# Summing the squares of six norms on GpSimd before the product with the ones

**Trace summary.** How to read it: one execution, slowest core, us unless ns; L and a number is a source line. 1 busy time by engine, 2 the same in 40 slices (tenths; PEclk the granted TensorE clock), 3 DMA queues, 4 the chain that set the end, 5 groups by cost and what they waited for, 6 DMA issues and landing times.

```text
span 2201.5 us, 53357 instructions
## 1 busy us (share of the span) xinstructions
PE 2126.1 (97%) x24524; PEld 1537.2 (70%) x24524; DVE 733.9 (33%) x1610; ACT 415.4 (19%) x871; POOL 25.3 (1%) x49
## 2 busy tenths in 40 slices
PE   6999999999999999999999999999999999999987
PEld 4766667768999976676677666766666566666655
DVE  4343454535766443543454421010101010000113
ACT  2411442111000023213522111011111011011112
POOL 0000000000000000000000000000000000000000
PEclk9999999999999999999999999999999999999999
DMA  6222222233334443122222328989898988989850
GB/s 246 96 78 79 87 88 80 92 124 131 135 134 151 138 148 126 68 80 88 96 71 98 115 96 317 393 308 387 320 365 338 353 343 341 354 322 382 318 224 24
DMA packets 64326, 425.68 MB, mean 193 GB/s; under 512 B 7648, under 2 KB 9952, under 8 KB 20192
## 3 DMA queue, kind: packets, MB, share of 16 engines
q1 hardware_dynamic: 59936, 408.58, 50.1%
q0 software_dynamic: 3472, 12.89, 1.5%
q10 hardware_dynamic: 688, 0.72, 0.1%
HBM read 414.58 MB, written 7.58 MB: 192 GB/s over the span
## 4 chain that ended last, share of the span: by engine, by line
PE 92%; DVE 4%; ACT 1%; issue 1%; DMA 1%; POOL 0%; DVEq 0%; SPq 0%; ACTq 0%
PE PJ L606 27%; PE Q L1190 17%; PE Q L1123 7%; PE Q L1218 6%; PE Q L1219 5%; PE PJ L1123 5%; PE Q L1191 4%; PE PJ L725 3%; PE Q L618 2%; PE Q L1167 2%; PE Q L1236 2%; PE Q L591 1%; PE Q L631 1%; PE Q L613 1%; PE PJ L1199 1%
## 5 line engine op out<-in xcount | busy, mean ns | idle before, releaser
L606 PE MATMUL PJ<-u,ring 128*128 128x320 f32 x2112 | 599.3, 438 | 11.4 <-ACT mix L1451 6.8
L606 PEld LDWEIGHTS PJ<-u,ring 128*128 128x128 f32 x2112 | 398.3, 191 | 184.0 <-issue 19.4
L1190 PE MATMUL Q<-ring,mix 128*32 128x256 f32 (+1 forms) x4224 | 289.9, 361 | 1.1 <-ACT mix L1676 0.9
L1191 PE MATMUL Q<-mix 128*32 128x256 f32 (+1 forms) x1344 | 281.0, 362 | 0.0
L1190 PEld LDWEIGHTS Q<-ring,mix 128*32 128x32 f32 x4224 | 170.2, 110 | 73.8 <-issue 9.2
L2428 DVE TENSOR_TENSOR mix<-mix,Q 128x256 f32<-128x256 f32 (+1 forms) x72 | 28.7, 399 | 576.4 <-PE Q L1191 351.1
L1191 PE MATMUL Q<-ring,mix 128*32 128x256 f32 (+1 forms) x960 | 197.7, 361 | 0.0
L1190 PE MATMUL Q<-mix 128*32 128x256 f32 (+1 forms) x2688 | 189.5, 363 | 0.0
L1191 PEld LDWEIGHTS Q<-mix 128*32 128x32 f32 x1344 | 142.9, 109 | 11.0
L1190 PEld LDWEIGHTS Q<-mix 128*32 128x32 f32 x2688 | 107.5, 109 | 59.6 <-issue 9.1
L1218 PE MATMUL Q<-mix 128*32 128x256 f32 x1728 | 129.7, 379 | 0.0
(11 more groups left out here) (459 smaller groups left out, 2773.5 us busy)
## 6 DMA issues: line engine op xcount, KB each, us to landing
ring<-in_slabs_dram SPq DMA_DIRECT2D x122, 1024.0 KB, 4.9
ring<-in_xslabs_dram SPq DMA_DIRECT2D x110, 1024.0 KB, 7.2
mix<-in_xslabs_dram SPq DMA_DIRECT2D x106, 1024.0 KB, 7.3
ring<-in_xslabs_dram SPq DMA_DIRECT2D x38, 768.0 KB, 5.6
mix<-in_xslabs_dram SPq DMA_DIRECT2D x26, 768.0 KB, 6.1
sts<-in_st_ssd_dram POOLq DMA_DIRECT2D x2, 1024.0 KB, 8.8
out_ssd_s_dram<-sts POOLq DMA_DIRECT2D x2, 1024.0 KB, 4.1
cst<-in_cst_dram SPq DMA_DIRECT2D x1, 1678.0 KB, 14.8
```

What stands on the lines that cost most here:

```text
L606: last = mmul(out, w[:, k - k0, j * 128:(j + 1) * 128], rhs[:, k, :], start=(start and k == k0), stop=(stop and k == k1 - 1))
L1190: mmul(out[TW * t:TW * t + TW, :], xg[:, k, TW * t:TW * t + TW], wa[:, k, :], start=(k == 0), stop=(k == KT - 1))
L1191: last = mmul(out[3 * TW:, :], xg[:, k, TW * a:TW * a + TW], wb[:, k, :], start=(k == 0), stop=(k == KT - 1))
```

**Timings so far.**

- time, median of 3 runs: 2204.55 us (2203.76 to 2207.89)
- span of the profiled execution: 2201.5 us
- PE busy: 2126.1 us (97%)
- DVE busy: 733.9 us (33%)
- ACT busy: 415.4 us (19%)
- POOL busy: 25.3 us (1%), 49 instructions, all DMA issues
- chain that ended last: PE 92%, DVE 4%, ACT 1%, issue 1%, DMA 1%

**Computes.**

```python
def rmsnorm(x, g):
    xf = x.astype(F32)
    y = xf * lax.rsqrt(jnp.mean(xf * xf, axis=-1, keepdims=True) + EPS)
    return (y * g.astype(F32)).astype(x.dtype)
...
    for l in range(DEPTH):
        ...
        mix, new = mixer_block(rmsnorm(h, prm['g_mix'][l]), st, wl, lb_all[l])
        h = h + mix
        u = rmsnorm(h, prm['g_ffn'][l])
        j = l // 2
        if l % 2 == 0:
            h = h + swiglu(u, prm['w_ff_gate'][j], prm['w_ff_up'][j], prm['w_ff_down'][j])
        else:
            h = h + moe_swiglu(u, prm['w_router'][j], prm['w_ex_gate'][j], prm['w_ex_up'][j], prm['w_ex_down'][j])
        pg = jax.nn.sigmoid(rmsnorm(h, prm['g_ple'][l]) @ prm['w_ple_gate'][l])
        h = h + pg * (p[l] @ prm['w_ple'][l])
        ...
    y = rmsnorm(h, prm['g_final'])
```

**Modification.** GpSimd adds the squares of tiles 1 to 5, one after the other, onto the square of tile 0, in norms 1 to 6. TensorE then multiplies three tiles with the ones in place of eight: the sum, tile 6 and tile 7. The product of the sum stands where that of tile 5 stood. Norm 0 is as before.

```diff
--- before.py
+++ after.py
@@ -271,6 +271,8 @@
         norm_act = Steps(sem("norm_act"), " ".join(f"sq{i}" for i in range(KT)) + " root")
         norm_pe = Steps(sem("norm_pe"), "ss")
         norm_dve = Steps(sem("norm_dve"), "rstd " + " ".join(f"u{i}" for i in range(KT // 2)))
+        sq_sum = sem("sq_sum")
+        N_SUM = 6
         setup_dve = Steps(sem("setup_dve"), "max sub sum rcp sm lb one")
         setup_act = Steps(sem("setup_act"), "exp")
         proj_pe, proj_ev = sem("proj_pe"), sem("proj_ev")
@@ -520,6 +522,14 @@
 
         @block.gpsimd
         def _(pool):
+            def square_sum(k):
+
+                for i in range(1, N_SUM):
+                    pool.wait_ge(*norm_act.at(k, f"sq{i}"))
+                    if i > 1:
+                        pool.wait_ge(sq_sum, (N_SUM - 1) * (k - 1) + i - 1)
+                    nc.gpsimd.tensor_tensor(sqh[:, 0, :], sqh[:, 0, :], sqh[:, i, :], ALU.add).then_inc(sq_sum, 1)
+
             for l in range(DEPTH):
                 if l:
 
@@ -569,6 +579,9 @@
 
                 pool.wait_ge(*ml_dve.at(l, "br"))
                 pool.dma_start(pt, pT[l]).then_inc(ple_in, 16)
+                square_sum(3 * l + 1)
+                square_sum(3 * l + 2)
+                square_sum(3 * l + 3)
             pool.wait_ge(out_sem, 16 * N_OUTS[0])
 
         N_CONSTS = 16
@@ -585,6 +598,12 @@
 
             def norm_tile(k, i):
 
+                if k and i < N_SUM - 1:
+                    return
+                if k and i == N_SUM - 1:
+                    pe.wait_ge(sq_sum, (N_SUM - 1) * k)
+                    mmul(Q0[:, 0, 0:T], ONES, sqh[:, 0, :], start=True, stop=False)
+                    return
                 pe.wait_ge(*norm_act.at(k, f"sq{i}"))
                 if k == 0 and i == 0:
                     pe.wait_ge(ones_in, 16)
```

**Effect.** The kernel now needs 0.62% less time.

| | before | after |
|---|---|---|
| median | 2204.55 us (2203.76 to 2211.80, 5 runs) | 2191.94 us (2190.78 to 2196.80, 5 runs) |
| ratio, 95% interval | | 0.9938 (0.9923 to 0.9953) |
| profiled execution: its own time, span | span 2201.5 us | 2191.94 us, span 2189.8 us |
| mean granted TensorE clock | 0.993 | 0.991 |

The account below looks back on a forecast made before the run. TensorE was taken to set the end where the change acts; 13.5 us from five streamed norms and likeliest 1 us from the exposed norm made 14.5 us less, 2190 us predicted, 8 times in 10 between 2185 and 2197.

Parts of the forecast that it names:

- A product: In five streamed norms, a norm tile of two matmuls costs TensorE 0.54 us; five dropped per norm give 13.5 us less.
- The adds: In the five streamed norms, GpSimd's adds should hide behind a 4.31 us tile of other work, costing nothing.
- the norm behind the experts: Sixth norm, exposed as all eight squares come at once: 4 us won to 1 us lost, likeliest 1 us won.
- The sum, 14.5 us: Over the six norms: 13.5 us from five streamed norms and likeliest 1 us from the exposed one, 14.5 us less.
- The way to a slower kernel: A GpSimd add of about 5 us: exposed norm loses some 18 us, about 2212 us in all; slower 0.03.

**Why the prediction was right, and what it left out.**

The prediction was 2190 us, with 2185 to 2197 us as its range; 2191.94 us was measured, 12.6 us less than before where 14.5 us less was forecast.

The main cause: TensorE's instruction stream sets the time in five of the six norms, and each ones-product that left the stream made it 0.54 us shorter. The distance between two projection tiles went from 4.85 to 4.31 us, and each of these norms became 2.69 or 2.70 us shorter, 13.5 us together. With the same five products left out and no adds at all, the four such norms ahead of the experts shrank by the same 2.69 us each; with three tiles summed in place of six, two products fewer, by 1.07 to 1.08 us; with the adds made beside all eight products, by nothing, and the whole time stayed the same (ratio 0.9995, 0.9980 to 1.0009).

Step by step:

- A product was priced at 0.54 us, from the chain of waits. That held. Its two instructions last 0.43 us each in the trace, and by these durations 60 of them would be 25.9 us; matmuls overlap, so the distance between neighbours is the price. Leaving the products out without adds gave 16.5 us (12.8 to 21.4), not 25.9.
- The adds were said to hide where a 4.31 us tile of other work lies between tile 5's square and its use. That held: in the whole trace TensorE waited once for an add, 1.55 us, in the norm behind the experts. The norm inside the down projection of layer 0 was counted among these streams without a row of its own; it shrank by the same 2.69 us.
- For the norm behind the experts, where all squares come at once, 1 us less was forecast within a span of 4 us less to 1 us more, with a GpSimd add bounded by 0.49 and 1.47 us. It became 0.89 us shorter, 10.12 to 9.23 us. With the products left out and no adds it took 7.41 us, so the five products were worth 2.71 us here too, and the adds cost 1.82 us, the only place where a cost of theirs is seen. One undisturbed add took 0.86 us, five chained ones 5.27 us, and TensorE got the sum 6.2 us behind the first square. The bounds held; that the figure picked inside them came within 0.1 us is luck, as no row had priced an add.
- The sum, 14.5 us, held for the six norms: 14.35 us less in the pair of traces. What it left out is that the rest of the kernel doesn't hold still. Between the two profiled executions 2.65 us came back outside the norms, in places where TensorE's clock fell to half in one of them and not in the other: four such places with the change and two without it, each worth 1.55 to 1.7 us. Thirteen runs of the unchanged kernel spread from 2202.22 us at a mean clock of 0.993 to 2214.87 us at 0.987. So the 1.9 us between 14.5 and 12.6 is within what one and the same program does, and is no sign of a wrong price.
- The way to a slower kernel, an add of about 5 us, was far off: the longest add lasted 2.54 us, in a norm where nothing waited for it.

The Trainium skill's GPSIMD Engine Reference (section 3.1) measures a GpSimd add of two f32 inputs of 2,048 columns at 1.96 times VectorE's. The trace is a little below: 0.864 us at the median against 0.491 us on VectorE for 128x320, 1.76 times.

**What to carry to other kernels.**

Where one engine's stream sets the time, price an instruction by the distance that it puts between its neighbours in the chain of waits, not by its own duration: here 0.54 us for two matmuls that last 0.43 us each. Work handed to an idle engine is free where other work lies between its last input and its use, and can cost time where all its inputs come at once, as in the norm behind the experts: 1.82 us there, as only a part of the 5.27 us of chained adds hid behind other products. Compare traces stage by stage: with and without the adds, four stages agreed to 0.01 us, while whole runs of one program differed by 12.65 us. Look at the granted clock of a stage as well: where TensorE worked at half speed for longer, it cost the norm behind the experts 1.6 us in one execution and 0.55 us in another, by estimates from the traces.

**What the runs showed of the hardware.**

A GpSimd add and some VectorE instructions don't run side by side. VectorE's adds of two SBUF inputs into h (each 128x320) before, and then after, in the norms where GpSimd's adds fall beside them, and GpSimd's own adds in after (durations in ns: min/median/max):

```profile
L1933 DVE TENSOR_TENSOR h<-h,mix x16: 491/491/493, 790.2 to 2189.4; 128x320 f32<-128x320 f32 x16
```
```profile
L1952 DVE TENSOR_TENSOR h<-h,mix x16: 491/1086/1092, 788.9 to 2177.7; 128x320 f32<-128x320 f32 x16
```
```profile
L531 POOL TENSOR_TENSOR mix<-mix x30: 857/864/2539, 489.0 to 2173.3; 128x320 f32<-128x320 f32 x30
```

Nine of the sixteen took 1.09 us in place of 0.49, and in the norm behind the experts three of VectorE's eight multiplications of h by a parameter took 0.98 to 1.00 us in place of 0.38. It also goes the other way, in the norm inside the down projection of layer 0, where VectorE has one instruction behind the other:

```profile
716.55 0.69 DVE L2423 TENSOR_TENSOR mix<-ring 128x512 f32<-128x512 f32 x1
716.62 2.54 POOL L531 TENSOR_TENSOR mix<-mix 128x320 f32<-128x320 f32 x1 [209.54 <-ACT mix L1388]
717.15 0.69 DVE L2424 TENSOR_TENSOR mix<-ring 128x512 f32<-128x512 f32 x1
717.75 0.69 DVE L2426 TENSOR_TENSOR mix<-mix,ring 128x512 f32<-128x512 f32 x1
718.48 1.24 DVE L2428 TENSOR_TENSOR mix<-ring,mix 128x512 f32<-128x512 f32 x1
```

An add that starts just behind the first of three VectorE instructions lasts 2.54 us, three times its usual 0.86, and the fourth VectorE instruction then takes 1.24 us where it took 0.69. All in all VectorE's busy time grew by 10.6 us (733.9 to 744.5), and went back to 733.9 when the adds were taken away. The Trainium skill's page SBUF — State Buffer (section Who interferes with whom) says that a VectorE instruction with two SBUF inputs contends with a GpSimd instruction that reads SBUF, and that whoever issues first holds the shared ports for its whole instruction. The trace agrees as far as it goes; that the blocked add let three VectorE instructions pass, not one, is how its 2.54 us read here. Behind the experts a part of it lay on the path. There two of the five chained adds were the longer ones:

```profile
L531 POOL TENSOR_TENSOR mix<-mix x2: 1057/1057/1057, 2138.1 to 2139.3; 128x320 f32<-128x320 f32 x2
```

They took 1.06 us in place of 0.86, each beside one of VectorE's instructions, so by an estimate 0.4 us of the 1.55 us that TensorE waited for the sum came from there. In the other norms nothing waited for it. What it costs where VectorE sets the time was not measured.
